# Modulation pairs ahead of the input turns, second-norm squares among the output tiles, and the 16-column decay/beta projection in four column groups

## The edit

Three edits. (1) On TensorE the first two modulation pairs and their turns now stand ahead of the transposes of the inputs; pairs 2 and 3 follow those transposes, ahead of the first mean of squares; ScalarE copies pairs 0 and 1 before its first squares and pairs 2 and 3 before the root. The transposes use five banks (3 to 7) in place of six. (2) In the output projection of each layer ScalarE squares tile v-1 and TensorE sums tile v-2 after output tile v, so that two of eight sums are left behind the last tile. (3) `ab` holds 32 columns of weights and streams all 512 tokens of H, four column groups at a time; ScalarE copies the bank to SBUF, and four small products with a selection matrix `sel16` add the groups and turn them.

```diff
 def names_ada_pe():
-    out = [("pair", 0), ("pair", 1), ("turn", 0), ("pair", 2), ("turn", 1), ("pair", 3), ("turn", 2), ("turn", 3)]
+    out = [("pair", 0), ("pair", 1), ("turn", 0), ("turn", 1), ("pair", 2), ("pair", 3), ("turn", 2), ("turn", 3)]
...
+    parts["sel16"] = np.broadcast_to(r % 32 - np.where(r >= 96, 16, 0), (P, 16)) == np.arange(16)[None, :]
...
             # TensorE, start
-            pe.wait_ge(s_xin, 16 * NTT)
-            for k in range(KT):
-                ...
+            pe.wait_ge(setup_act.sem, setup_act["silu_c"])
+            for p in range(2):
+                ada_pair(p, p)
+            pe.wait_ge(s_const, 16)
+            for p in range(2):
+                ada_turn(p, 2, 8 * p)
+            pe.wait_ge(s_xin, 16 * NTT)
+            for k in range(KT):
+                if k >= 5:
+                    pe.wait_ge(setup_dve.sem, setup_dve[f"x{k - 5}"])
+                for i in range(NTT):
+                    m_ = tp(bank[3 + k % 5][:, P * i:P * i + P], T[:, 2 * i + k // 4, P * (k % 4):P * (k % 4) + P])
+                m_.then_inc(setup_pe.next(f"x{k}"), 1)
+            for p in range(2, 4):
+                ada_pair(p, p % 2)
...
                 mean_square("n1", bank[3], full)
...
-                    for p in range(FIRST_PAIRS):
-                        ada_pair(p, p % 2)
-                        if p:
-                            ada_turn(p - 1, 2, 8 * (p - 1))
-                    ada_turn(FIRST_PAIRS - 1, 2, 8 * (FIRST_PAIRS - 1))
+                    for p in range(2, FIRST_PAIRS):
+                        ada_turn(p, 2, 8 * p)
...
             # TensorE, decay and beta
-                for tt in range(NTT):
-                    for k in range(KT):
-                        last = mm(bank[3][:, 16 * tt:16 * tt + 16], H[:, k, P * tt:P * tt + P], wab[l][:, k, :],
-                                  start=(k == 0), stop=(k == KT - 1))
-                last.then_inc(e["ab"].next("ab"), 1)
+                w16 = wab[l][:].rearrange("p k n -> p (k n)")
+                for k in range(KT):
+                    g_, c_ = 32 * (k % 4), 16 * k - (16 if k % 4 == 3 else 0)
+                    last = mm(bank[3][g_:g_ + 32, :], w16[:, c_:c_ + 32], H[:, k, :], start=(k < 4), stop=(k >= 4))
+                last.then_inc(e["ab"].next("abT"), 1)
                 for r_ in range(3, 6):
                     rot(r_)
+                pe.wait_ge(e["aba"].sem, e["aba"]["abT"])
+                for tt in range(NTT):
+                    last = mm(bank[3][:, 16 * tt:16 * tt + 16], T[:, T_RT + 3, P * tt:P * tt + P], cm("sel16"), start=True, stop=True)
+                last.then_inc(e["ab"].next("ab"), 1)
...
             # TensorE, output tiles
+                        if v >= SPLIT_MERGE + 2:
+                            mean_part("n2", bank[3], lat, v - SPLIT_MERGE - 2)
...
-                mean_square("n2", bank[3], lat)
+                for k in range(KT - 2, KT):
+                    mean_part("n2", bank[3], lat, k)
...
             # ScalarE
+                    for p in range(2):
+                        ada_ev(p, p)
                     act.wait_ge(setup_dve.sem, setup_dve["x7"])
...
                 squares("n1", full, 0)
                 if l == 0:
-                    for p in range(FIRST_PAIRS):
+                    for p in range(2, FIRST_PAIRS):
                         ada_ev(p, p % 2)
+                root("n1", full)
...
+                act.wait_ge(e["ab"].sem, e["ab"]["abT"])
+                sc.activation(T[:, T_RT + 3, :], bank[3][:, :], ACT.Copy).then_inc(e["aba"].next("abT"), 1)
                 for n_ in range(4):
                     square(n_)
...
                         piece_hi(w + 3)
+                        if v > SPLIT_MERGE:
+                            square_x("n2", lat, v - SPLIT_MERGE - 1, U + TILES_MERGE)
...
-                squares("n2", lat, U - TILES_OUT)
+                square_x("n2", lat, KT - 1, U - TILES_OUT)
+                root("n2", lat)
```

More of the change, by code:

```diff
@@ L445, in build @@
             e["lo"] = on("lo_dve", parts)
-            e["ab"] = on("ab_pe", ["ab", "G"])
+            e["ab"] = on("ab_pe", ["abT", "ab", "G"])
             e["abd"] = on("ab_dve", ["ab", "x", "beta_g", "negG"])
-            e["aba"] = on("ab_act", ["ea", "e", "ln"])
+            e["aba"] = on("ab_act", ["abT", "ea", "e", "ln"])
             e["sq"] = on("sq_act", list(range(20)))
@@ L874, in _, with mean_part @@
                 K = K_LAYER[l]
+                def mean_part(w, bk, cols, k):
+                    pe.wait_ge(e[w + "sq"].sem, e[w + "sq"][k])
+                    last = mm(bk[:, cols], cm("ones"), T[:, k, cols], start=(k == 0), stop=(k == KT - 1))
+                    if k == KT - 1:
+                        last.then_inc(e[w + "ms"].next("ms"), 1)
                 def mean_square(w, bk, cols):
                     for k in range(KT):
-                        pe.wait_ge(e[w + "sq"].sem, e[w + "sq"][k])
-                        last = mm(bk[:, cols], cm("ones"), T[:, k, cols], start=(k == 0), stop=(k == KT - 1))
-                    last.then_inc(e[w + "ms"].next("ms"), 1)
+                        mean_part(w, bk, cols, k)
                 if l == 0:
                     pe.wait_ge(setup_dve.sem, setup_dve["x7"])
-                    pe.wait_ge(s_const, 16)
                 mean_square("n1", bank[3], full)
@@ L890, in _ @@
                         tp(bank[4 + i][:, 0:n], rows_[i // 2]).then_inc(setup_pe.next(f"rows{i}"), 1)
-                    pe.wait_ge(setup_act.sem, setup_act["silu_c"])
-                    for p in range(FIRST_PAIRS):
-                        ada_pair(p, p % 2)
-                        if p:
-                            ada_turn(p - 1, 2, 8 * (p - 1))
-                    ada_turn(FIRST_PAIRS - 1, 2, 8 * (FIRST_PAIRS - 1))
+                    for p in range(2, FIRST_PAIRS):
+                        ada_turn(p, 2, 8 * p)
                     last_in.clear()
@@ L1450, in taken, with square_x, root @@
                     ins.then_inc(s_taken[u % 2], 1)
+                def square_x(w, cols, k, u0):
+                    if u0:
+                        act.wait_ge(s_taken[(u0 + k) % 2], (u0 + k) // 2 + 2)
+                    sc.activation(T[:, k, cols], X[:, k, cols], ACT.Square).then_inc(e[w + "sq"].next(k), 1)
                 def squares(w, cols, u0):
                     for k in range(KT):
-                        if u0:
-                            act.wait_ge(s_taken[(u0 + k) % 2], (u0 + k) // 2 + 2)
-                        sc.activation(T[:, k, cols], X[:, k, cols], ACT.Square).then_inc(e[w + "sq"].next(k), 1)
+                        square_x(w, cols, k, u0)
+                def root(w, cols):
                     act.wait_ge(e[w + "ms"].sem, e[w + "ms"]["ms"])
@@ L1486, in _ @@
                 if l == 0:
-                    for p in range(FIRST_PAIRS):
+                    for p in range(2, FIRST_PAIRS):
                         ada_ev(p, p % 2)
+                root("n1", full)
+                if l == 0:
                     ada_mod(FIRST_PAIRS - 1, 2, 4 * FIRST_PAIRS)
@@ L1579, in _ @@
                     if g_ < 4 and r_ == 0:
+                        if j == 0:
+                            act.wait_ge(e["ab"].sem, e["ab"]["ab"])
                         roots(g_)
@@ L1846, in _ @@
                 dve.wait_ge(setup_pe.sem, setup_pe[f"x{k}"])
-                ve.tensor_copy(X[:, k, :], bank[2 + k % 6][:, :]).then_inc(setup_dve.next(f"x{k}"), 1)
+                ve.tensor_copy(X[:, k, :], bank[3 + k % 5][:, :]).then_inc(setup_dve.next(f"x{k}"), 1)
             for l in range(DEPTH):
```

## The program it belongs to

```python
mod = (silu(c) @ w_ada[l] + b_ada[l])              # 6*1024 columns, for x and for ctx
sh1, sc1, g1, sh2, sc2, g2 = split(mod, 6)
h = rms_norm(x, norm_mix_g) * (1 + sc1) + sh1       # first norm ("n1")
na_p, dn_qkv, dn_z, dn_ab, sc_p, gate_p = split(h @ w_in, ...)   # dn_ab: 16 columns, decay and beta
...                                                  # three mixers, gates
x = x + g1 * (merged @ w_out)
h = rms_norm(x, norm_ffn_g) * (1 + sc2) + sh2       # second norm ("n2")
x = x + g2 * grouped_moe(h, ...)
```

## The kernel as it stood

| | before |
|---|---|
| time, median of 3 (lowest to highest) | 2320.72 us (2317.17 to 2329.86) |
| profiled execution: its own time / its span | 2323.18 us / 2321.5 us |
| mean granted TensorE clock | 0.922 |
| TensorE matmul busy | 2047.8 us, 88% of the span |
| VectorE / ScalarE / GpSimd busy | 54% / 45% / 16% |
| chain that ended last, by engine | PE 67%, DMA 14%, DVE 8%, ACT 5% |

### One profiled run, no edit

One profiled execution on the slowest core, in us unless ns is written; L12 is line 12 of the kernel. 1 busy time (PEld: TensorE's weight loads), 2 busy tenths in 40 slices (PEclk: granted clock), 3 DMA queues, 4 the chain that ended last, 5 costly groups with the idle time before them and its releaser, 6 DMA issues.

```text
span 2321.5 us, 34065 instructions
## 1 busy us (share of the span) xinstructions
PE 2047.8 (88%) x13945; PEld 1622.1 (70%) x13945; DVE 1252.2 (54%) x1777; ACT 1034.3 (45%) x1392; POOL 376.5 (16%) x371
## 2 busy tenths in 40 slices
PE   4899979999998999879999749999998997899995
PEld 3687434457886887577777628786788996777774
DVE  2375102255445334368888653925554655688884
ACT  2332422333125333437777533254324444677772
POOL 3056000002420000011111110910132000111110
PEclk9898979869999999979999959999999997899997
DMA  8535667500001342249999935562000672899994
GB/s 245 132 107 146 192 206 222 188 1 2 2 2 55 91 109 73 73 152 378 389 387 393 334 101 103 100 121 67 2 3 2 145 182 91 291 376 362 392 392 158
DMA packets 248305, 392.82 MB, mean 169 GB/s; under 512 B 8046, under 2 KB 131204, under 8 KB 248048
## 3 DMA queue, kind: packets, MB, share of 16 engines
q1 hardware_dynamic: 232512, 339.76, 46.7%
q0 software_dynamic: 14640, 47.99, 5.9%
q10 hardware_dynamic: 1024, 3.22, 0.4%
HBM read 369.84 MB, written 21.10 MB: 168 GB/s over the span
## 4 chain that ended last, share of the span: by engine, by line
PE 67%; DMA 14%; DVE 8%; ACT 5%; issue 4%; POOL 1%; ACTq 0%; DVEq 0%; SPq 0%; POOLq 0%
PE bank L827 34%; DMA W<-in_moe_w_gate_dram 8%; PE bank L811 3%; DVE W_R L2236 2%; PE bank L1323 2%; PE bank L1060 2%; PE bank L1039 2%; PE bank L1325 2%; PE bank L1324 2%; PE bank L1139 2%; DMA W<-in_w_in_dram 2%; DMA T<-h_rows,slot_tok 2%; PE bank L1144 2%; PE bank L852 2%; PE bank L879 1%
## 5 line engine op out<-in xcount | busy, mean ns | idle before, releaser
L827 PE MATMUL bank<-T_R 128*128 128x512 f32 (+1 forms) x1792 | 525.0, 361 | 59.4 <-DVE T_R L1865 34.7
L2236 DVE TENSOR_TENSOR W_R<-W,T_R 128x2048 fp32r<-128x2048 f32 x192 | 430.7, 2285 | 16.3 <-ACT T_R L1750 14.7
L1750 ACT ACTIVATE T_R<-W 128x2048 fp32r<-128x2048 f32 x192 | 367.4, 1918 | 137.9 <-DMA W<-in_moe_w_gate_dram 61.9
L827 PEld LDWEIGHTS bank<-T_R 128*128 128x128 f32 x1792 | 335.8, 197 | 111.4 <-issue 46.1
L827 PE MATMUL bank<-T_R,W_R 128*128 128x512 f32 (+1 forms) x1088 | 387.3, 356 | 0.0
L827 PEld LDWEIGHTS bank<-T_R,W_R 128*128 128x128 f32 x1088 | 213.2, 196 | 26.5
L1323 PE MATMUL bank<-T_R 128*128 128x512 f32 x512 | 206.5, 403 | 18.3 <-DVE W_R L2236 18.3
L811 PE MATMUL bank<-C,T 128*128 128x128 f32 (+2 forms) x731 | 123.7, 310 | 107.8 <-DVE T L2367 34.8
L811 PEld LDWEIGHTS bank<-C,T 128*128 128x128 f32 (+2 forms) x731 | 94.7, 158 | 162.9 <-DVE T L2367 35.7
L1325 PE MATMUL bank<-T_R 128*128 128x512 f32 x512 | 200.9, 392 | 0.0
L1324 PE MATMUL bank<-W_R,T_R 128*128 128x512 f32 x512 | 200.5, 392 | 0.0
(11 more groups left out here) (262 smaller groups left out, 3215.3 us busy)
## 6 DMA issues: line engine op xcount, KB each, us to landing
W<-in_w_in_dram SPq DMA_DIRECT2D x64, 1024.0 KB, 11.2
W<-in_moe_w_gate_dram SPq DMA_DIRECT2D x64, 1024.0 KB, 8.8
W<-in_moe_w_up_dram SPq DMA_DIRECT2D x64, 1024.0 KB, 8.4
W<-in_moe_w_down_dram SPq DMA_DIRECT2D x64, 1024.0 KB, 7.7
W<-in_w_ada_dram SPq DMA_DIRECT2D x48, 1024.0 KB, 9.2
y_rows<-T POOLq DMA_DIRECT2D x32, 512.0 KB, 6.5
W<-in_w_out_dram SPq DMA_DIRECT2D x8, 1024.0 KB, 6.7
W<-in_w_branch_na_dram SPq DMA_DIRECT2D x4, 1024.0 KB, 5.3
```

The costliest lines, as they stand in the source:

```text
L827: last = mm(bank[b][:, TOK - w_:TOK], a_, r_, start=(k == 0), stop=(k == n - 1))
L1750: sc.activation(flat(hi_exp(C_, q)), flat(w_view(C_, 4)), ACT.Copy).then_inc(s_hi, 1)
L2236: ve.tensor_tensor(flat(lo_view(C_, 4)), flat(w_view(C_, 4)), flat(hi_exp(C_, q)), ALU.subtract).then_inc(s_lo, 1)
```

## Measured

| | before | after |
|---|---|---|
| time, median | 2320.62 us (2317.17 to 2329.86) | 2297.45 us (2289.96 to 2302.97) |
| profiled execution: its own time / its span | 2323.18 / 2321.5 us | 2302.97 / 2301.3 us |
| mean granted TensorE clock | 0.922 | 0.924 |
| TensorE matmul busy | 2047.8 us | 2031.5 us |

A forecast was written before the change was run, and what follows sets the result against it. The prediction took the first tile to be held by a late w_in chunk and the small products to lie all on the chain. It summed 8 + 15 + 4 + 0.5 = 27.5 us, kept 27: 2294 us, range 2281 to 2310.

The forecast's parts named there:

- The large term: Decay and beta projection of both layers: 8 us saved in layer 0 and 7 in layer 1, plus 4 from the clock.
- Decay and beta: Projection `ab`: 16 products of 512 columns replace 64 small ones, saving 8 us in layer 0 and 7 in layer 1.
- 4 for the clock: Next tiles behind `ab`: another 4 us over both layers if the clock now stays up.
- The wait of the last rotations for VectorE: Behind the decay and beta products: the last rotations then wait for the rope on VectorE; no separate size given.
- The start: Two pairs ahead turn the ring some 15 us sooner; first projection tile at about 61, 8 us saved, 4 to 13 possible.
- Second norm: Six sums among the output tiles: only the exposed start is saved, less a ScalarE table load; 0.5 us in all.
- The strongest case against: Whole kernel: mean granted clock falls from 0.922 to 0.911, matmul grows some 25 us, time near 2319; no separate chance given.

## Looking back

### Why the prediction came out as it did

The forecast was 2294 us with a range of 2281 to 2310, and 2297.45 was measured. The total was close, but one of its terms was wrong by some 6 us, and a loss of about 4 us that it didn't name came on top. The large term held in its size, though more of it was clock than forecast. Part of the closeness is luck: the terms below are read from two profiled executions that differ by 20.2 us, and the medians by 23.2.

**Decay and beta (8 + 7 us, and 4 for the clock): right in size, and the main cause of the outcome.** The forecast was that 16 products in column groups would be cheaper than 64 small ones, by 8 and 7 us in the two layers, and that the tiles behind them would gain 4 from the clock. The change replaced 64 instructions that stream 16 columns against a 128x128 block of H, 9.97 and 9.30 us, by 16 that stream 512 tokens, 1.92 us a layer. With this edit alone on the kernel before the time was 2300.78 us against 2318.97, a ratio of 0.9929 (0.9904 to 0.9954). Over the stretch around the product the three kernels with the old form took 25.4 to 28.7 us in layer 0 and 18.2 in layer 1; the four with the new form took 16.4 to 18.1 and 9.1. That is 9.9 us between the means (27.07 and 17.20) and 9.1, together the forecast 19. Without the column groups, with the operands exchanged all the same, the stretch took 21.7 and 14.4 us: the exchange gives 5.4 + 3.8 us by these means and the groups 4.5 + 5.3. The Trainium skill, in "TensorEngine Tiling (Array Packing)", section "When to Use Tiling", names this step, a swap of stationary and streaming operand with four column tiles, for a streamed side of 32 columns; here it has 16. The traces agree on the groups: 7.04 us in one group and 1.92 in four is a factor of 3.7.

**The clock inside this term was more than forecast.** In all three kernels with the old form the granted clock fell inside the product. In layer 1 of the kernel before it was 1.00 over 1508 to 1512 us and 0.50 over 1513 to 1516.5, two levels that are 2.4 and 1.2 GHz, and TensorE was busy with nothing but the small products meanwhile. They took 0.105 us each on the first and 0.184 on the second. At the full clock all 64 would have taken about 6.7 us (an estimate from the first of these prices), and the same work in one column group took 7.04. So the exchange of the operands by itself saved TensorE no work. What it gave is the clock, which stayed at 1.00 with 512 streamed columns: in layer 1 the rotations behind the product went from 2.91 to 1.67 us and the next tile from 5.20 to 3.70. The groups saved the work. By the same estimate, in each layer 1.9 us for the product and 0.8 for the four turning products stand in place of 6.7, so 4.0 us are work, and the clock gave the other 5.1 of 9.1 in layer 1 and 5.9 of 9.9 in layer 0. The forecast put some 15 us to the product and 4 to the clock; the sum held because the forecast took 9.97 and 9.30 us, which already had the low clock in them, as the price of the product. The wait of the last rotations for VectorE that it expected didn't come: they begin at 207.34 us, where the product ends, and TensorE has no idle time ahead of them.

In layer 0 the granted clock over 208 to 220 us was 0.66 before and 1.00 with the new projection alone. The next tile took 9.76 us before, 8.81 in the changed kernel and 7.11 with the projection alone, so how much comes back there differs from kernel to kernel: in two of the four kernels with column groups the clock fell once more in that tile, to 0.50 over 212 to 214 us.

**What was not forecast: in the attention of layer 1 a longer low clock took part of it back.** Early in that attention TensorE waits 3.48 us for VectorE, in both kernels. The windows behind this wait, of the kernel before (us, busy and count of PE, PEld, DVE, ACT, POOL, then granted clock, DMA share, GB/s):

```profile
1606.00:1612.00 6.00, 6.00 (x16) 3.12 (x16) 2.39 (x7) 2.53 (x6) 0.00 (x0) 0.56 0.00 0
1612.00:1617.00 5.00, 5.00 (x29) 3.12 (x28) 3.87 (x11) 1.96 (x6) 0.00 (x0) 1.00 0.00 0
```

and of the kernel after:

```profile
1590.00:1594.00 4.00, 4.00 (x12) 2.17 (x12) 0.89 (x2) 1.22 (x3) 0.00 (x0) 0.50 0.00 0
1594.00:1602.00 8.00, 8.00 (x27) 4.78 (x25) 3.55 (x11) 2.53 (x6) 0.00 (x0) 0.56 0.00 0
```

The same instructions run at the low level for 6 us behind the wait before and for 16 after, and the lead shrinks there from 19.4 to 15.1 us. The kernel with the new projection alone loses 4.1 us at the same place, the one without column groups 1.8. All five kernels with the exchanged operands have the longer low stretch, 10 to 16 us, and none of the three without, one trace of each. It goes with the edit in these traces; by what way, nearly 90 us after the product, wasn't tried and stays open.

**The start (8 us forecast): this is the step that failed.** The forecast was that w_ada's first pairs, put ahead, would turn the ring of weight buffers some 15 us sooner, that pair 1 would hold the input turns "some 5 us", and that the first projection tile would come at 61 us. The turns were held 15.6: the second to fourth chunks of w_ada came at 25.0, 29.6 and 32.3 us, the last of them 10.2 us after the 22.1 at which the turns of the inputs began before, and behind it its product and the turns of both pairs took another 5.4. The first tile stood at 67.67. It stood at 65.6 to 67.7 in the three kernels with this start and at 68.7 to 69.9 in the three with the old one, 2.5 us between the means. With the start alone changed the time was 2319.04 us, a ratio of 0.9997 (0.9977 to 1.0017), though the first tile of that run stood at 65.61. The forecast counted about three chunks in by 22.1 us. In bytes that was nearly so, 2.69 MB. What it missed is that a chunk is of use only when it is complete, and the queue worked on several at once: at 25.0 us it had moved 3.34 MB, the bytes of three chunks, and only then was the second complete. The DMA engines were shared as well: in 5 to 24 us the weights got 2.35 MB through, the inputs 2.11 and the constants and small loads 1.77. The weights' queue went by packets of 1.0 KB and the inputs' by 3.5 KB. The Trainium skill says, in "DMA: Bandwidth & Descriptors", section "Queues, rings and completion order", that a DMA engine goes round its queues packet by packet. The trace doesn't show turns of one packet each: the queues of weights, constants and inputs moved 2337, 1096 and 608 packets in that stretch, and how far each had work waiting the profile doesn't say. The weights moved less for their share of the engines' time than the inputs, 2.35 MB for 41.6% against 2.11 MB for 30.0%. No run changed the packet size to test what it is worth.

The late pair was not all of it. With the turns moved ahead again they began at 22.1 us, and the first tile still stood at 67.36, because the mean of squares now waited behind pair 3, whose second chunk landed at 43.2. With the mean ahead of pairs 2 and 3 as well, the tile came at 61.45 us and the time was 2290.44, a ratio of 0.9878 (0.985 to 0.9906); then the second chunk of w_in, at 55.5 us, bound. So in the changed kernel the ring does turn sooner, but by 7 us and not 15 (the first chunk of w_in is asked for at 36.5 instead of 43.2), and the chain of mean, root, scaling and low parts starts 16 us later (46.6 instead of 30.3) and takes its place.

**Second norm (0.5 us forecast): right in kind.** The output tiles leave TensorE no gaps, so sums among them cost what they save behind them. The stretch from the first output tile's addition to the router's product shrank by 0.6 us in layer 0 and 0.5 in layer 1, the same within 0.01 us in all kernels with the edit. The edit alone measured a ratio of 1.0017 (0.9997 to 1.0036), no gain.

**What is left.** Between the two router products and the ends of the layers the profiled execution lost 3.6 us in layer 0 and won 4.1 in layer 1. Neither goes with any one edit: over the eight traces the first of these stretches (router product to the next mean of squares) took 394.8 to 400.1 us and the second (router product to the end) 369.1 to 377.8. They are the experts' stages, where transfers are on the chain, and their spread is as large as the small terms of this sum.

**The strongest case against (2319 us, by the clock falling to 0.911)** didn't occur: the mean granted clock was 0.924.

### What to carry to other kernels

Where a product has few output columns, hold the narrow side, stream the long one, and set the partial sums in column groups: here the groups saved the work, and the exchange alone only kept the clock up. Before a row's time is taken as the price of its instructions, look whether the granted clock changed inside it. Moving work ahead of a wait pays only if its own input is there; look up when each load lands while all the first transfers run together, and what chain the moved work now stands in front of. A sum moved among tiles of a busy engine is worth only the start that it uncovers.

### What the runs showed of the hardware

- A clock gain at one place was followed by a loss at another; that the one brings the other isn't shown. Behind the same 3.48 us wait, TensorE stayed at its low level for 6 us in the kernel before and for about 16 in the changed one.
- Sixteen instructions of 512 fp32 columns took 7.04 us in one column group, 0.44 us each, and 1.92 us in four. The 64 instructions of 16 columns before took 9.30 to 9.97: 0.105 us each while the granted clock was 1.00 and 0.184 while it was 0.50, with weight loads on record the whole time (4.00 of 4.00 us).
- TensorE at 100% busy by the profile can be granted the low clock: it fell from 1.00 to 0.50 inside the 64 small products of layer 1 in all three kernels that have them, and stayed at 1.00 through 7.04 us of the same work streamed by 512 columns.
- A 1 MB chunk of weights asked for in the first microseconds arrived at 25.0 us, while its predecessor was there by 8.4 us: the inputs and constants, on other queues, took 3.88 of the 6.23 MB that moved in 5 to 24 us, and over 1.2 of the 3.34 MB that the weights' own queue had moved by then were of later chunks.
